# A decoder trunk on one core: who issues the first loads, and in which order the first norms and constants are made

### What is the reference?

```python
def rms_norm(x, g):
    y = x * lax.rsqrt(jnp.mean(x * x, axis=-1, keepdims=True) + EPS)
    return y * g

def reference(x, positions, ln1_g, w_in, ...):      # x is 1 x 256 x 1024, float32
    cos, sin = rotary_tables(positions, x.dtype)
    for l in range(DEPTH):                          # 2 layers
        h = rms_norm(x, ln1_g[l])
        proj = h @ w_in[l]
        ...
        lam = (jnp.exp(jnp.sum(lam_q1[l] * lam_k1[l]))
               - jnp.exp(jnp.sum(lam_q2[l] * lam_k2[l])) + lambda_init)
        oa = oa[:, :DIFF_HEADS] - lam * oa[:, DIFF_HEADS:]
        oa = rms_norm(oa, subln_g[l]) * (1.0 - lambda_init)
        ...
        x = x + (g_a * ya + g_f * yf) @ w_o[l]
        h2 = rms_norm(x, ln2_g[l])
        x = x + hierarchical_moe(h2, ...)           # 32 experts, two for each token
    return x
```

### What does the change do?

SyncE issues the rows first (each tile with a semaphore of its own), then weight chunks 0, 1, 2. The small loads are issued by ScalarE, before its first work. VectorE norms the rows of layer 0 first and makes the constants behind that; those that need the exponential, the gains and the sine come behind the second half of the split of chunk 0. In layer 0 ScalarE does the second half of its split of chunk 0, then the sine, behind the scaled copies of the normed rows; the exponential comes behind the gains copy.

```diff
--- before.py
+++ after.py
@@ -257,7 +257,7 @@
 
 
         landed = {m: sem(f"landed_{m}") for m in PLACES}
-        angles_in, rows_in, x_loaded, params_in = sem("angles_in"), sem("rows_in"), sem("x_loaded"), sem("params_in")
+        angles_in, rows_in, x_loaded, params_in = sem("angles_in"), sem("rows_in"), [sem(f"x_loaded_{t}") for t in range(TT)], sem("params_in")
         late_in = sem("late_in")
         w_hi, w_lo = sem("w_hi"), sem("w_lo")
         fz_w_hi, fz_w_lo = sem("fz_w_hi"), sem("fz_w_lo")
@@ -353,27 +353,6 @@
                 flat = a.rearrange("l n -> (l n)").unsqueeze(0)
                 return flat.broadcast_to([P, flat.shape[1]]).rearrange("p (l n) -> p l n", l=L)
 
-            def first_params():
-
-                for t in range(TT):
-                    load(pos_i[:, t:t + 1], positions[:, P * t:P * (t + 1)].rearrange("b p -> p b"), angles_in)
-                for i, g in enumerate((lam_q1, lam_k1, lam_q2, lam_k2)):
-                    load(lam_v[:, i, :, :], to_all(g), angles_in)
-                load(xr[:, :, :], x.rearrange("b (t p) d -> p (b t) d", p=P), x_loaded)
-                load(stage[0:L * KD, :], ln1_g.rearrange("l (c p) -> (l c) p", p=P), rows_in)
-                load(stage[L * KD:2 * L * KD, :], ln2_g.rearrange("l (c p) -> (l c) p", p=P), rows_in)
-                load(stage[2 * L * KD:2 * L * KD + L, :], subln_g, rows_in)
-
-            def later_params():
-
-                for i in range(L):
-                    load(w_fz[:, i, :, :], w_in[i, :, FZ:FZ + FOX].rearrange("(c p) n -> p c n", p=P), params_in)
-                load(gain2[:, :, :], ln2_g.rearrange("l (p k) -> p l k", p=P), params_in)
-                for i in range(L):
-                    load(bf[:, i:i + 1], b_forget[i:i + 1, :].rearrange("l n -> n l"), params_in)
-                for i, g in enumerate((q_norm_diff_g, k_norm_diff_g, q_norm_fox_g, k_norm_fox_g)):
-                    load(qk_gain[:, i, :, :], to_all(g), params_in)
-
             def router_params():
                 load(br[:, :, 0:G], to_all(b_router_group), late_in)
                 load(br[:, :, G:G + E], to_all(b_router_expert), late_in)
@@ -426,8 +405,6 @@
                         h = 512 * (n - W_O)
                         src = of_layer(w_o, l)[:, :, h:h + 512].rearrange("a (c p) n -> p (a c) n", p=P)
                     sp.dma_start(dst, src).then_inc(landed[SLOT_OF[n]], 16)
-                    if first and n == 0:
-                        later_params()
                     if first and n == 2:
                         router_params()
 
@@ -456,7 +433,8 @@
                     sp.wait_ge(ov_down, before * (4 * E) + 4 * E)
                     sp.sem_inc(ov_passed, 1)
 
-            first_params()
+            for t in range(TT):
+                load(xr[:, t, :], x[0, P * t:P * (t + 1), :], x_loaded[t])
             front(0, True)
             for l in range(L - 1):
                 experts(l)
@@ -503,17 +481,36 @@
 
         @block.scalar
         def _(act):
-            act.wait_ge(lam_sums, 1)
-            act.activation(lam_s[:, :, :], lam_s[:, :, :], ACT.Exp).then_inc(lam_exp, 1)
+            def load(dst, src, landed):
+                act.dma_start(dst, src).then_inc(landed, 16)
+
+            def to_all(a):
+
+                flat = a.rearrange("l n -> (l n)").unsqueeze(0)
+                return flat.broadcast_to([P, flat.shape[1]]).rearrange("p (l n) -> p l n", l=L)
+
+            load(stage[0:L * KD, :], ln1_g.rearrange("l (c p) -> (l c) p", p=P), rows_in)
+            load(stage[L * KD:2 * L * KD, :], ln2_g.rearrange("l (c p) -> (l c) p", p=P), rows_in)
+            load(stage[2 * L * KD:2 * L * KD + L, :], subln_g, rows_in)
+            for t in range(TT):
+                load(pos_i[:, t:t + 1], positions[:, P * t:P * (t + 1)].rearrange("b p -> p b"), angles_in)
+            for i, g in enumerate((lam_q1, lam_k1, lam_q2, lam_k2)):
+                load(lam_v[:, i, :, :], to_all(g), angles_in)
+            for i in range(L):
+                load(w_fz[:, i, :, :], w_in[i, :, FZ:FZ + FOX].rearrange("(c p) n -> p c n", p=P), params_in)
+            load(gain2[:, :, :], ln2_g.rearrange("l (p k) -> p l k", p=P), params_in)
+            for i in range(L):
+                load(bf[:, i:i + 1], b_forget[i:i + 1, :].rearrange("l n -> n l"), params_in)
+            for i, g in enumerate((q_norm_diff_g, k_norm_diff_g, q_norm_fox_g, k_norm_fox_g)):
+                load(qk_gain[:, i, :, :], to_all(g), params_in)
             act.wait_ge(consts_made, 1)
             act.activation(tri_strict_r[:, :], tri_strict[:, :], ACT.Copy)
             act.activation(ones_r[:, :], ones[:, :], ACT.Copy)
             act.activation(ident_r[:, :], ident[:, :], ACT.Copy)
             act.wait_ge(gains_psum, 1)
             act.activation(gains[:, :], ps[:, 0, 0:2 * L * KD + L], ACT.Copy).then_inc(gains_sb, 1)
-            act.wait_ge(angles_ready, 1)
-            act.activation(sincos[:, :, :, :], angle[:, :, :, :], ACT.Sin).then_inc(sincos_ready, 1)
-            act.drain()
+            act.wait_ge(lam_sums, 1)
+            act.activation(lam_s[:, :, :], lam_s[:, :, :], ACT.Exp).then_inc(lam_exp, 1)
 
             for l in range(L):
                 def split_hi(n, q, quarters):
@@ -530,7 +527,8 @@
 
 
                 split_hi(0, 0, 2)
-                split_hi(0, 2, 2)
+                if l:
+                    split_hi(0, 2, 2)
 
                 for b in range(4):
                     act.wait_ge(hT_psum, l * 8 + b + 1)
@@ -538,6 +536,10 @@
                         last = act.activation(h_hi[:, c, :], ps[:, b, (c % 2) * T:(c % 2 + 1) * T], ACT.Copy,
                                               scale=gains[:, bass.ds(l * KD + c, 1)])
                     last.then_inc(h_hi_ready, 1)
+                if l == 0:
+                    split_hi(0, 2, 2)
+                    act.wait_ge(angles_ready, 1)
+                    act.activation(sincos[:, :, :, :], angle[:, :, :, :], ACT.Sin).then_inc(sincos_ready, 1)
                 act.wait_ge(params_in, 16 * PARAMS)
                 act.activation(gain2_now[:, :], gain2[:, bass.ds(l, 1), :].rearrange("p a k -> p (a k)"), ACT.Copy)
                 act.activation(route_gain[:, :], gains[:, bass.ds(l * KD + L * KD, KD)], ACT.Copy)
@@ -654,56 +656,58 @@
             done = dve.drain
 
 
-            dve.memset(flag_f[:, :], 0.0)
-            dve.wait_ge(consts_made, 1)
-            dve.wait_ge(angles_in, 16 * ANGLES)
-            dve.tensor_tensor(lam_p[:, 0, :, :], lam_v[:, 0, :, :], lam_v[:, 1, :, :], ALU.mult)
...
-            dve.tensor_scalar(angle[:, :, :, :], angle[:, :, :, :], 3.1415925, -3.1415925, ALU.min,
-                              ALU.max).then_inc(angles_ready, 1)
-            dve.wait_ge(lam_exp, 1)
-            dve.tensor_tensor(neg_lam[:, :], lam_s[:, 1, :], lam_s[:, 0, :], ALU.subtract)
-            dve.wait_ge(gains_sb, 1)
-            for l in range(L):
-                dve.tensor_scalar(sub_gain[:, l:l + 1], gains[:, 2 * L * KD + l:2 * L * KD + l + 1],
-                                  1.0 - lam_init(l), None, ALU.mult)
-            done()
-            for l in range(L):
-                dve.tensor_scalar(neg_lam[:, l:l + 1], neg_lam[:, l:l + 1], -lam_init(l), None, ALU.add)
-            dve.wait_ge(sincos_ready, 1)
-            dve.wait_ge(x_loaded, 16)
-            done()
+            def constants():
+                dve.memset(flag_f[:, :], 0.0)
+                dve.wait_ge(consts_made, 1)
+                dve.wait_ge(angles_in, 16 * ANGLES)
+                dve.tensor_tensor(lam_p[:, 0, :, :], lam_v[:, 0, :, :], lam_v[:, 1, :, :], ALU.mult)
...
+                dve.tensor_scalar(angle[:, :, :, :], angle[:, :, :, :], 3.1415925, -3.1415925, ALU.min,
+                                  ALU.max).then_inc(angles_ready, 1)
+
+            def constants_of_exp():
+                dve.wait_ge(lam_exp, 1)
+                dve.tensor_tensor(neg_lam[:, :], lam_s[:, 1, :], lam_s[:, 0, :], ALU.subtract)
+                dve.wait_ge(gains_sb, 1)
+                for i in range(L):
+                    dve.tensor_scalar(sub_gain[:, i:i + 1], gains[:, 2 * L * KD + i:2 * L * KD + i + 1],
+                                      1.0 - lam_init(i), None, ALU.mult)
+                done()
+                for i in range(L):
+                    dve.tensor_scalar(neg_lam[:, i:i + 1], neg_lam[:, i:i + 1], -lam_init(i), None, ALU.add)
+                dve.wait_ge(sincos_ready, 1)
+                done()
 
             for l in range(L):
                 def square_mean(k, t):
@@ -724,11 +728,14 @@
                                       part_of(ring_split, HI_SLOT[n], q, quarters).bitcast(F32),
                                       ALU.subtract).then_inc(w_lo, quarters)
 
-                dve.tensor_copy(sub_gain_now[:, :], sub_gain[:, bass.ds(l, 1)])
                 for t in range(TT):
+                    if l == 0:
+                        dve.wait_ge(x_loaded[t], 16)
```

(63 more changed lines are left out.)

### What does the profiler show before the change?

The page is one execution under the profiler, slowest core; times in us unless marked ns, Lnnn a source line. Parts: engine busy times, 40 slices in busy tenths (PEclk is TensorE's granted clock), DMA queues, the critical chain, the costliest instruction groups (busy, mean ns, idle before and its releaser), DMA issues.

```text
span 1382.4 us, 17054 instructions
## 1 busy us (share of the span) xinstructions
PE 1318.9 (95%) x7251; PEld 786.8 (57%) x7251; DVE 557.1 (40%) x1046; ACT 303.8 (22%) x490; POOL 71.0 (5%) x62
## 2 busy tenths in 40 slices
PE   4999999999999999999889999999999999999997
PEld 3878997445444544444368799964544454445442
DVE  5766764232223222322177675742222222222222
ACT  4546542000000010000145464320010001000000
POOL 1430000000000000000024200000000000000000
PEclk9999999999999999999999999999999999999999
DMA  7551449999999999999945334499999999999996
GB/s 233 191 183 63 183 148 400 389 422 420 421 421 421 421 421 422 421 421 422 412 160 182 123 122 183 188 369 421 422 420 421 422 421 421 421 421 421 421 421 257
DMA packets 88484, 465.59 MB, mean 337 GB/s; under 512 B 11058, under 2 KB 12116, under 8 KB 39252
## 3 DMA queue, kind: packets, MB, share of 16 engines
q1 hardware_dynamic: 88404, 464.43, 82.7%
HBM read 463.37 MB, written 1.05 MB: 336 GB/s over the span
## 4 chain that ended last, share of the span: by engine, by line
issue 51%; PE 32%; DMA 7%; POOL 3%; SPq 2%; POOLq 2%; DVE 1%; DVEq 0%; ACT 0%
PE ps L1447 12%; PE ps L1192 7%; PE ps L1504 6%; DMA vq<-in_w_exp_up_dram 5%; POOL rstd L500 3%; DMA ring<-in_w_exp_gate_dram 2%; PE ps L1206 2%; SPq L390 2%; PE ps L1208 2%; PE ps L1207 2%; POOLq L499 2%; PE ps L1283 0%; PE ps L1491 0%; DVE ring_split L723 0%; PE ps L1346 0%
## 5 line engine op out<-in xcount | busy, mean ns | idle before, releaser
L1447 PE MATMUL ps<-ring,qkd 128*64 128x512 f32 x1248 | 279.4, 595 | 10.1 <-DMA ring<-in_w_exp_gate_dram 9.2
L1447 PEld LDWEIGHTS ps<-ring,qkd 128*64 128x64 f32 x1248 | 87.0, 137 | 179.4 <-issue 160.4
L1504 PE MATMUL ps<-ring,qkT 128*64 128x512 f32 x800 | 179.0, 596 | 1.5 <-ACT qkT L631 1.4
L1206 PE MATMUL ps<-ring_split 128*128 128x256 f32 (+1 forms) x448 | 153.0, 342 | 3.1 <-DVE ring_split L723 2.4
L1090 DVE TENSOR_TENSOR xr<-xr,ps 128x512 f32<-128x512 f32 x120 | 74.4, 682 | 195.6 <-PE ps L1192 195.6
L1208 PE MATMUL ps<-ring_split 128*128 128x256 f32 (+1 forms) x448 | 147.4, 329 | 0.0
L1207 PE MATMUL ps<-ring_split 128*128 128x256 f32 (+1 forms) x448 | 147.3, 329 | 0.0
L1192 PEld LDWEIGHTS ps<-pT_split,hn 128*128 128x128 f32 x1024 | 119.1, 192 | 26.0 <-issue 26.0
L1081 DVE SCALAR_TENSOR_TENSOR qkT_split<-ps,slot_gate,qkd_split 128x512 fp32r<-128x512 f32 x64 | 48.0, 751 | 206.7 <-ACT qkd_split L636 206.7
L723 DVE TENSOR_TENSOR ring_split<-ring,ring_split 128x2048 fp32r<-128x2048 f32 (+1 forms) x60 | 127.5, 2143 | 4.1 <-ACT ring_split L528 4.0
L1192 PE MATMUL ps<-pT_split,hn 128*128 128x128 f32 x1024 | 127.7, 278 | 1.5 <-DVE pT_split L1051 1.5
(11 more groups left out here) (238 smaller groups left out, 1449.3 us busy)
## 6 DMA issues: line engine op xcount, KB each, us to landing
ring<-in_w_exp_down_dram SPq DMA_DIRECT2D x50, 2048.0 KB, 25.9
ring<-in_w_exp_gate_dram SPq DMA_DIRECT2D x42, 2048.0 KB, 23.9
ring<-in_w_exp_up_dram SPq DMA_DIRECT2D x36, 2048.0 KB, 27.3
ring<-in_w_in_dram SPq DMA_DIRECT2D x20, 2048.0 KB, 8.0
qkT<-in_w_exp_gate_dram SPq DMA_DIRECT2D x12, 2048.0 KB, 26.0
gT<-in_w_exp_up_dram SPq DMA_DIRECT2D x10, 2048.0 KB, 22.9
qkT<-in_w_exp_up_dram SPq DMA_DIRECT2D x10, 2048.0 KB, 24.4
vq<-in_w_exp_gate_dram SPq DMA_DIRECT2D x10, 2048.0 KB, 24.3
```

What stands on the lines that cost most here:

```text
L1206: mm(out_ap, a_hi, b_hi, start=(i == 0), stop=False)
L1447: last = mm(ps[half, bank, :], a[:, half], b[e], start=(i == 0), stop=(i == len(parts) - 1))
L1504: done = mm(ps[half, 4 + h, :], hidT[:, f, half], w[:, e, c, 512 * h:512 * (h + 1)], start=(f == 0), stop=(f == KF - 1))
```

### How fast was the old version?

| | |
|---|---|
| median of 3 runs | 1381.34 us (1381.0 to 1381.35) |
| the profiled execution | 1384.16 us, its span 1382.4 us |
| TensorE matmul (PE) busy | 1318.9 us (95%) |
| VectorE (DVE) busy | 557.1 us (40%) |
| ScalarE (ACT) busy | 303.8 us (22%) |
| DMA | 465.59 MB, mean 337 GB/s |
| TensorE's granted clock, mean | 0.991 |

### What happened to the run time?

The edit hardly moved the run time (+0.28%).

| | before | after |
|---|---|---|
| median, 20 runs each | 1383.55 us (1381.0 to 1390.09) | 1388.02 us (1385.6 to 1392.39) |
| span of the profiled execution | 1382.4 us | 1386.3 us |
| TensorE matmul (PE) busy | 1318.9 us | 1318.4 us |
| ScalarE (ACT) busy | 303.8 us | 303.0 us |

The ratio is 1.0028, 95% interval 1.0018 to 1.0039: the kernel became slower, by 2.5 to 5.4 us of 1383.55, and the time lies outside the forecast range. The work is the same; what changed is when it starts.

What follows compares the result with a forecast made beforehand. The prediction took the arrival of rows and weights, not TensorE, to bound the start. It summed 1381.3 - 2.2 (earlier split) + 0.7 (lost pace) = 1379.8 us, range 1376.5 to 1384.0.

Steps and rivals of the forecast that it cites:

- an earlier start: Start of the kernel: ScalarE's split of the first weight chunk begins at 14.7 us, 2.2 us earlier than before.
- a slower pace: First projection: more TensorE matmuls start 0.43 us apart, not 0.23, as transposes lie well ahead; 0.7 us lost.
- TensorE's start sets the end almost one to one: TensorE, busy 197.36 of the last 204.00 us up to 240 us, passes a start shift to the end nearly fully.
- Rows and weights come earlier: Loads at the start: x issued near 0.8 us, weights near 1.7, landing at 12.8; norm, transposes and constants leave the path.
- ScalarE's own issues would keep it until 10.5 to 17.5 us, and the split would start at 14.7: ScalarE before the split: issues sum to 9.5 to 16.5 us, then copies and table load; split between 12.5 and 19.
- TensorE starts 5.1 to 5.4 us behind the split: First projection: the distance from ScalarE's split to TensorE's first matmul stays 5.1 to 5.4 us.
- The order of VectorE and ScalarE matters little: Behind the split: order a little changed, half the split behind the scaled copies; wait for that half stays near 0.8 us.
- The forecast's own strongest case for a slower kernel: Small-element loads hold ScalarE's queue as SyncE's: free at 17.3, split at 19.5, 1384.6 us; slower by over 0.2%: 0.17.

### Why was the prediction wrong?

The main cause of the slowdown: ScalarE, which has to split the first weight chunk before TensorE can begin, spent its first 20.66 us issuing small loads, 15.2 of them (5.48 to 20.66) on nine loads of parameters that nothing needs before the split. It began the split at 22.77 us, 9.0 us behind the landing of the chunk at 13.7, and TensorE's projection began 5.62 us later than before. With these nine loads alone put back on SyncE, the split began at 14.90 us, TensorE at 20.56, 1.73 us before the unchanged kernel, and the kernel took 1382.38 us, against 1388.02 with the change and 1383.55 without it; that it is below the last is not shown, as its interval (0.9972 to 1.0000) reaches up to no difference.

The prediction of 1379.8 us was 1381.3 - 2.2 (an earlier start) + 0.7 (a slower pace). It is 8.2 us too low. 2.2 of these lie in the base: 1381.3 was the median of three runs, and over 20 runs the kernel before takes 1383.55. The other 6.0 are the change itself, forecast at -1.5 us and measured at +4.5. Point by point:

- **TensorE's start sets the end almost one to one.** It held: 5.62 us at the first projection matmul, 5.60 at the end of the first projection, 5.62 at the transposes ahead of the attention. In the profiled pair 3.9 us reached the end of the span. The rest, 1.67 us, went in these 32 transposes, which took 5.33 us in the unchanged kernel, with a granted clock of 0.65 over four of these microseconds, and 3.66 in the changed one at 1.00. The timed ratio says 2.5 to 5.4 us, its upper end just under 5.6; whether that stretch of clock is also what holds the timed medians (4.5 us apart) under 5.6 stays open.
- **Rows and weights come earlier.** They did: chunk 0 was forecast for 12.8 us and landed at 13.7; VectorE had both tiles normed at 9.5. The constants, forecast to be over at 14, only began at 14.34, since VectorE waited 4.81 us for the lambda vectors; with ScalarE busy until 20.66 that held up nothing. With the nine loads back on SyncE it did: the split came only behind the exponential of the lambda sums, at 14.90, though the chunk was there at 13.4. The transposes were to leave the path with the norms. They did not: TensorE waits for ScalarE's copy of the gains before them, so they started at 22.83, with the split, though the rows were normed at 9.5.
- **ScalarE's own issues would keep it until 10.5 to 17.5 us, and the split would start at 14.7.** This is the step that failed. The 16.5 us that the same issues took in SyncE's queue were read as an upper bound, because the weights ahead of them in that queue held three of them up (6.56 us for the two w_fz loads, 3.36 for the second gain load). It was taken that, in another queue, this hold would go, or at worst stay as long as it had been. It did not go: the w_fz pair took 4.23 us, the gain load 6.88, the bf pair 1.79 where it had taken 0.71, and the whole row 19.9, 3.4 more than the upper bound. SyncE's own issues were held in the same stretch: its first router load, of 4 KB, took 7.01 us from 9.01, beside the gain load's 6.88 from 9.74. Transfers issued by SyncE hold up the issues of ScalarE: with the second weight chunk and all that SyncE issues behind it kept back until the small loads had landed, the nine issues took 10.7 us instead of 15.2. The first weight chunk was in flight for most of that time, and in that run the gain load's issue ended at 13.50, when the chunk landed (issued at 1.7, 11.8 us to landing). Why the remaining 10.7 us are so long, by that chunk or by the loads' small pieces, stays open. The table load and the copies behind the issues took 2.1 us, within the 1 to 2.5 forecast. So ScalarE was free at 20.66 us and not between 10.5 and 17.5, and the term was mis-sized by 8.1 us, a split at 22.77 for one at 14.7. The Trainium skill's page "DMA: Bandwidth & Descriptors", section "Issuing engines are not separate DMA queues", says that DMAs of scalar, sync and gpsimd run on the same 16 DMA engines and interleave, and that using several issuers only saves the time on the sequencer, which it calls usually small relative to the DMA itself. The trace is in keeping with the first: the DMA engines' busy share over the first 20 us rose from 0.58 to 0.90, and loads of both queues were held at once. The issue time itself was not small here: this row of small loads took 19.9 us of ScalarE's time.
- **TensorE starts 5.1 to 5.4 us behind the split.** Right in number: 5.14 us (22.77 to 27.91), and 5.14 again with the second chunk held back. It rested on transposes well ahead of the matmuls, and in both these runs they started with the split. Where they did lie ahead, at 9.30 us with the nine loads back on SyncE, the distance was 5.66 us, and with the old loads and the new order 5.68.
- **0.7 us lost at the slow pace of the first matmuls.** The pace was lost, the time was not. Six starts lie 0.43 us or so apart behind 28.50 us, where it had been three behind 22.88; but the gap in the matmuls' starts at the wait for the second half of the split shrank from 1.18 us (25.75 to 26.93) to 0.48 (32.07 to 32.55), and 5.62 us at the first matmul became 5.60 at the end of the projection. The reason given for the pace, transposes that lie well ahead, does not fit the runs either: with the second chunk held back the transposes ran just in front of the matmuls, and 13 starts were 0.43 us apart; with the nine loads back on SyncE they lay 7.6 us ahead, and it was 7.
- **The order of VectorE and ScalarE matters little.** True beside the old loads: alone it took 1384.27 us against 1383.56. It matters once ScalarE is late: the new loads with the old order took 1396.44 us.

The forecast's own strongest case for a slower kernel, the small loads holding ScalarE as they had held SyncE, named the right step; it had the split at 19.5 and 1384.6 us, and a slower kernel had a chance of 0.17. It was too mild by 3.3 us at the split, since it took the old durations as the worst that could come.

### What carries over to other kernels?

Issuing a load costs the time of the engine that issues it. Most issues here took 0.4 to 0.6 us, but that of an 8 KB load took 6.88 on ScalarE while large transfers were in flight that another engine had issued. Before a row of loads is moved to an engine that has the first compute on the critical path, read how long each issue takes in the profile and ask which of them anything needs before that compute; the others stay on the engine that has nothing else to do. A long issue in a full queue is no sign that another queue will be faster, and its old duration is no upper bound: here the same 18 issues took 16.5 us in the old queue and 19.9 in the new one.

### What was not expected of the hardware?

- The issue of one small load (the 8 KB gain load) took 6.88 us on ScalarE while three 2 MB chunks had been issued on SyncE, and 4.19 us with one of them in flight. Behind that one on SyncE's own queue it took 3.36 us in the unchanged kernel and 4.37 with the nine loads back on SyncE.
- TensorE's first projection matmuls (128x512) start 0.43 us apart and later ones 0.23, and how many are slow differs: from 22.88 to 24.15 us before; from 28.50 to 31.06 after; from 21.15 to 24.14 with the nine loads back on SyncE; and from 23.95 to 29.50 with the second chunk held back, a run that lost 0.96 us between its first matmul (1.07 us later than before) and the end of its first projection (2.03 later). The granted clock is 1.00 in the rows of these stretches, before, after and with the second chunk held back, though the pace is near half of the later one; no run here explains the difference.
